# A decoder layer on one core: gate weights one batch ahead, new keys as chunks, two score groups a batch

## The edit

The first five gate tiles (before: three and a half) lie ahead of the sample attention: 8 half tiles over the 32 steps of the prompt attention in place of 4, and a further half tile at its end. SyncE issues the gate weights of a tile one batch earlier, after the keys of the next batch and ahead of the values; VectorE splits them after the transposes and the maxima. New keys become a further chunk (32 rows, padded with zeros to 128) beside the page keys and beside the window keys, so that a batch has two groups of scores (9 and 6 chunks) in place of three groups (4, 4 and 5 chunks) and 32 small matmuls. The queries are first copied as they lie, and spread into their padded form after the prompt attention (VectorE zeroes, ScalarE copies). All keys of batch 0 are fetched during the prompt attention, and 12 of its 13 chunks are transposed there; the other keys of batch 1 but two come after the first scores.

```diff
-        GP = 3
-        for e in (8, 8, 8, 8):
+        GP = 5
+        for e in (4, 4, 4, 4, 4, 4, 4, 4):
...
+        FILL0, FILLS, FILL_LAST = (24, 12, 12), (12, 36, 4, 4, 4), (24, 12)
+        def fill_at(b):
+            return sum(FILL0) + sum(FILLS) * b
+        def ended(lo, hi):
+            return [((48 * GP + 23 + p) // 48, (48 * GP + 23 + p) % 48 // 24) for p in range(24, hi + 1, 24) if p > lo]
         def ends_in(b):
-            return [half_of(i) for i in range(3 * b + 1, min(3 * b + 4, 2 * (15 - GP)))]
+            at = fill_at(b)
+            cuts = (at, at + FILLS[0], at + FILLS[0] + FILLS[1], fill_at(b + 1))
+            return [ended(c, d) for c, d in zip(cuts, cuts[1:])]
+        def tiles_in(b):
+            return [n for part in ends_in(b) for n, hf in part if hf]
...
 # SyncE
+            for ch in range(NPG):
+                sp.dma_start(key_rows(0, ch), page_of(ck_v, page0[ch])).then_inc(k_in[ch], 16)
             gate_weights(3)
...
+            for d in range(NDW):
+                sp.dma_start(key_rows(0, NPG + d), window(sk_v, 0, d)).then_inc(k0_in, 16)
+            fox_values(0, page0, 0, 7)
+            page = page_regs(1)
+            for n in range(5, GP + 3):
+                gate_weights(n)
             sp.wait_ge(at_ok, 32)
-            for ch in range(4, NALL):
+            fox_values(0, page0, 7, NPG)
+            other_values(0)
+            sp.wait_ge(sc_ps, 1)
+            for ch in range(NPG + 3):
                 key(1, ch, page)
-            fox_values(0, page0, 4, NPG)
-            other_values(0)
             following = page_regs(2)
-            for b in range(DB - 1):
-                for n, hf in ends_in(b):
-                    if hf and n + 2 < 16:
+            for b in range(-1, DB - 1):
+                if b >= 0 and b < DB - 2:
+                    for ch in range(NALL):
+                        if ch in (0, NPG):
+                            sp.wait_ge(sc_ps, 2 * (b + 1) + 1 + ch // NPG)
+                        key(b + 2, ch, following)
+                for n in tiles_in(b + 1) if b < DB - 2 else ():
+                    if n + 2 < 16:
                         gate_weights(n + 2)
-                if b < DB - 2:
-                    for ch in range(NALL):
-                        if ch in (0, 4, NPG):
-                            sp.wait_ge(sc_ps, 3 * (b + 1) + 1 + ch // 4)
-                        key(b + 2, ch, following)
...
 # ScalarE
+            for k in range(2):
+                for j in range(2):
+                    nc.scalar.copy(QR[:, k, j, :, :, DS * j:DS * j + DS], Q0[:, k, j]).then_inc(qr_moved, 1)
...
 # VectorE
-            FIRST_KEYS = (19, 22, 23, 26, 27, 30, 31)
+            FIRST_KEYS = (7, 11, 15, 18, 19, 22, 23, 26, 27, 29, 30, 31)
...
+            dve.wait_ge(pt_ps, 2 * NST)
+            V.memset(QR, 0.0).then_inc(qr_zero, 1)
...
             for b in range(DB - 1):
-                splits = [n + 2 if hf else None for n, hf in ends_in(b)]
-                for ch in range(4):
+                early, late, rest = ends_in(b)
+                for ch in range(NPG):
                     keysT(b + 1, ch)
-                if splits[0]:
-                    w_lo(splits[0], splits[0] % 2)
-                for ch in range(4, NALL):
+                if b:
+                    splits_of(ends_in(b - 1)[2])
+                for ch in range(NPG, NALL):
                     keysT(b + 1, ch)
-                if splits[1]:
-                    w_lo(splits[1], splits[1] % 2)
                 recip(b)
                 fox_bias(b + 1)
                 softmax_max(b + 1)
                 out_rows(b)
-                if splits[2]:
-                    w_lo(splits[2], splits[2] % 2)
+                splits_of(early + late)
...
 # TensorE
-                first, n, k, at = ((0, 4, 0, 0), (4, 4, 0, 128), (NPG, NDW, 1, 264))[g]
-                keys = (K0, K0, D0)[g] if b == 0 else (G0, G1, GD)[g]
-                f0 = 4 if b == 0 and g == 1 else 0
+                keys, at = (KX if k == 0 else D0 if b == 0 else GD), (0, 288)[k]
+                n = (1 + NPG, NDW + 1)[k]
                 for e in range(4):
                     for c in range(NPAIR):
                         d = 32 * (4 * c + e)
                         for a in range(4):
-                            x = mm(bank[a][32 * c:32 * c + 8, at:at + 32 * n], queries(k, b, c, e, a),
-                                   keys[32 * a:32 * a + 32, f0:f0 + n, d:d + 32], start=(e == 0), stop=(e == 3))
-                if g == 2:
-                    for k in range(2):
-                        for e in range(4):
-                            for c in range(NPAIR):
-                                d = 32 * (4 * c + e) + DS * b
-                                x = mm(bank[0][32 * c:32 * c + 8, 256 + DS * k:256 + DS * k + DS], queries(k, b, c, e, 0),
-                                       KN[:, k, d:d + DS], start=(e == 0), stop=(e == 3))
+                            x = mm(bank[a][32 * c:32 * c + 8, at:at + 32 * n], QR[32 * a:32 * a + 32, k, e // 2, 2 * c + e % 2, b, :],
+                                   keys[32 * a:32 * a + 32, :, d:d + 32], start=(e == 0), stop=(e == 3))
                 x.then_inc(sc_ps, 1)
...
             for b in range(DB - 1):
-                fill(12)
                 scores(b + 1, 0)
-                fill(12)
+                fill(FILLS[0])
                 scores(b + 1, 1)
-                fill(12)
-                scores(b + 1, 2)
-                fill(16)
+                fill(FILLS[1])
                 outputs(b)
-                fill(8)
                 probs_T(b + 1, 0)
-                fill(4)
+                fill(FILLS[2])
                 probs_T(b + 1, 1)
                 out_rows_T(b)
-                fill(4)
+                fill(FILLS[3])
                 probs_T(b + 1, 2)
-                fill(4)
+                fill(FILLS[4])
                 probs_T(b + 1, 3)
```

More of the change, by code:

```diff
@@ L134, in program @@
         rinv = put([4, 1])
+        KN0 = put([W], cur[0])
+        negcT = put([TP], cur[0], part=8)
+        put([512])
+        KX = put([1 + NPG, W], cur[0])
+        put([512])
         mrow, mneg, rsum, ri = [a[:, 0:2].rearrange("p a b -> p (a b)") for a in (mx, negm, rs, rinv)]
         mxs = put([10], MXat)
-        QR = put([2, 2, NPAIR, 2, DB, 8], cur[0])
-        VnL = [put([W], cur[0] + W * k) for k in range(2)]
-        G0 = put([4, W], cur[0] + 2048)
+        GF = KX[:, 1:]
         xT = put([KT, T])
@@ L166, in program @@
         kT = put([2 * NPAIR, T], Z + 21248)
-        negc = put([H, TP], Z + 12664)
+        negc = put([H, TP], Z + 12544)
         PP = [put([2, TP], Z + at) for at in (2048, 3072, 33024)]
         PTs = put([2, 2, TP], Z + 30976)
-        K0 = put([NPG, W], Z + 12664)
-        D0 = put([NDW, W], Z + 10104)
+        Q0 = put([2, 2, NPAIR * 2, DB, DS], Z + 11184)
+        D0 = put([NDW + 1, W], Z + 12208)
+        V0 = put([3, W], Z + 15360)
         WR = put([4, 1024], Z)
@@ L178, in program @@
         Vn = [put([W], Z + at) for at in (27904, 33640)]
-        G1 = put([4, W], Z + 2048)
-        GD = put([NDW, W], Z + 28416)
+        QR = put([2, 2, NPAIR * 2, DB, 8], Z + 2048)
+        VnL = [put([W], Z + 2048 + W * k) for k in range(2)]
+        GD = put([NDW + 1, W], Z + 28416)
         S1 = put([SCOLS], Z + 31488)
@@ L201, in key_rows @@
         def key_rows(b, ch):
-            if b == 0:
-                return K0[:, ch, :] if ch < NPG else D0[:, ch - NPG, :]
-            return G0[:, ch, :] if ch < 4 else G1[:, ch - 4, :] if ch < NPG else GD[:, ch - NPG, :]
+            if ch < NPG:
+                return GF[:, ch, :]
+            return (D0 if b == 0 else GD)[:, ch - NPG, :]
         def value_rows(b, k, ch):
+            if b == 0 and k == 0 and 4 <= ch < 7:
+                return V0[:, ch - 4, :]
             if b < DB - 1:
@@ L317, in values_in, with queries_flat @@
             return (vf_in, vd_in)[k] if b < DB - 1 else v_last[k]
[L319 to L323, removed]
+        def queries_flat(k):
+            return Q0[:, k].rearrange("p j c b q -> p (j c b q)")
         block = ctx.enter_context(nc.Block())
@@ L409, in _ @@
             gate_weights(2)
[L410 to L414, removed]
             sp.wait_ge(x_moved, 16)
             sp.wait_ge(fT_ps, 1)
-            for ch in range(4):
-                key(1, ch, page)
+            for ch in range(NPG):
+                sp.dma_start(key_rows(0, ch), page_of(ck_v, page0[ch])).then_inc(k_in[ch], 16)
@@ L419, in _ @@
             gate_weights(3)
+            sp.wait_ge(sts, 16 * 4)
+            sp.wait_ge(st_v, 16 * 2)
+            for d in range(3, NDW):
+                key(1, NPG + d, page0)
             gate_weights(4)
             sp.wait_ge(s_mx, 2 * 16)
[L422 to L427, removed]
+            for d in range(NDW):
+                sp.dma_start(key_rows(0, NPG + d), window(sk_v, 0, d)).then_inc(k0_in, 16)
@@ L489, in _ @@
```

(106 more changed lines are left out.)

45 lines of the change are left out of this document (20 added, 25 removed).

## What the kernel has to compute

```python
h  = rmsnorm(x);  z = h @ w_in    # [q_fox k_fox v_fox f_fox q_dsw k_dsw v_dsw g_fox g_dsw]
A  = fox_attention(...)           # logit = q.k/8 + sums of log-sigmoid(f + b_f), causal
B  = dilated_attention(...)       # rotary; distances 0, d, .. 128 d for d in (1, 4, 16)
m  = sigmoid(g_fox) * (A @ w_o_fox) + sigmoid(g_dsw) * (B @ w_o_dsw)
x  = x + m @ w_out
x  = x + swiglu(rmsnorm(x))       # hidden 2816

def fox_sample(q, k_new, v_new, lf_new, pool_k, pool_v, pool_lf, page_table):
    kp = pool_k[page_table].reshape(DB, -1, H, hd)
    vp = pool_v[page_table].reshape(DB, -1, H, hd)
    k_all = jnp.concatenate([kp, k_new], axis=1)
    v_all = jnp.concatenate([vp, v_new], axis=1)
    ...
    s = jnp.einsum('bqhd,bkhd->bhqk', q, k_all) * SCALE
    s = s + c[:, :, P:, None] - c[:, :, None, :]
    s = jnp.where(mask, s, -jnp.inf)
    return jnp.einsum('bhqk,bkhd->bqhd', jax.nn.softmax(s, axis=-1), v_all)
```

## Where the time went without the edit

| | us |
|---|---|
| median of three runs | 1075.29 (1074.46 to 1078.27) |
| the profiled execution | 1077.17, its span 1075.3 |

### One profiled run, no edit

How to read it: one execution, slowest core, us unless ns; L and a number is a source line. 1 busy time by engine, 2 the same in 40 slices (tenths; PEclk the granted TensorE clock), 3 DMA queues, 4 the chain that set the end, 5 groups by cost and what they waited for, 6 DMA issues and landing times.

```text
span 1075.3 us, 26476 instructions
## 1 busy us (share of the span) xinstructions
PE 975.4 (91%) x11206; PEld 872.9 (81%) x11206; DVE 533.1 (50%) x1120; ACT 347.7 (32%) x657; POOL 111.2 (10%) x175
## 2 busy tenths in 40 slices
PE   6999999887777877858779999999999999999998
PEld 5777777555556666646669999999999999999998
DVE  4456871667775425424246645644554555422221
ACT  7445433455532222111226333322222222212111
POOL 2330010120052121101000012000000000000000
PEclk8999999899998898888889999999999999999999
DMA  6866793736435876767746532232223232133331
GB/s 220 320 238 238 256 358 129 234 138 239 162 113 177 277 257 210 234 226 245 244 159 203 140 91 80 86 90 88 88 78 98 78 97 59 33 103 102 97 97 32
DMA packets 152897, 172.36 MB, mean 160 GB/s; under 512 B 11601, under 2 KB 116449, under 8 KB 151905
## 3 DMA queue, kind: packets, MB, share of 16 engines
q1 hardware_dynamic: 141712, 149.76, 43.3%
q10 hardware_dynamic: 6112, 15.05, 4.0%
q0 software_dynamic: 4976, 6.17, 1.8%
HBM read 161.74 MB, written 42.63 MB: 190 GB/s over the span
## 4 chain that ended last, share of the span: by engine, by line
PE 76%; DVE 10%; ACT 5%; issue 5%; SPq 3%; DMA 2%; ACTq 0%
PE bank L1270 40%; PE bank L1324 9%; PE bank L1417 7%; PE bank L1606 4%; PE bank L1505 4%; ACT buffer L746 2%; PE bank L1543 2%; DVE buffer L1068 2%; DMA buffer<-in_w_in 1%; DVE buffer L1083 1%; DVE buffer L1054 1%; PE bank L1468 1%; SPq L388 1%; DVE wqkv_split L918 1%; ACT w_split L691 1%
## 5 line engine op out<-in xcount | busy, mean ns | idle before, releaser
L1270 PE MATMUL bank<-x_split,w_split 128*128 128x272 f32 x2016 | 253.6, 288 | 0.0
L1270 PEld LDWEIGHTS bank<-x_split,w_split 128*128 128x128 f32 x2016 | 253.5, 189 | 0.0
L1041 DVE TENSOR_TENSOR w_split<-buffer,w_split 128x1024 fp32r<-128x1024 f32 x75 | 97.0, 1293 | 142.7 <-ACT w_split L691 140.4
L1324 PE MATMUL bank<-wqkv_split,x_split 128*128 128x512 f32 x576 | 140.9, 403 | 4.7 <-ACT buffer L608 4.2
L1324 PEld LDWEIGHTS bank<-wqkv_split,x_split 128*128 128x128 f32 x576 | 108.8, 191 | 32.2 <-issue 6.9
L1270 PE MATMUL bank<-h_split,wd_split 128*128 128x272 f32 x1056 | 134.1, 288 | 0.0
L1270 PEld LDWEIGHTS bank<-h_split,wd_split 128*128 128x128 f32 x1056 | 132.8, 188 | 0.1
L1417 PE MATMUL bank<-x_split,w_split 128*128 128x272 f32 x720 | 127.5, 322 | 1.6 <-DVE w_split L1041 1.2
L1417 PEld LDWEIGHTS bank<-x_split,w_split 128*128 128x128 f32 x720 | 106.0, 209 | 24.0 <-issue 20.6
L691 ACT CAST w_split<-buffer 128x1024 fp32r<-128x1024 f32 x75 | 78.4, 1046 | 62.8 <-DMA buffer<-in_w_in 25.1
L1505 PE MATMUL bank<-buffer,buffer 32*8 32x128 f32 (+1 forms) x3072 | 51.5, 304 | 43.6 <-DVE buffer L1083 32.2
(11 more groups left out here) (212 smaller groups left out, 1134.7 us busy)
## 6 DMA issues: line engine op xcount, KB each, us to landing
buffer<-in_cache_k_fox SPq DMA_DIRECT2D x64, 256.0 KB, 4.1
buffer<-in_cache_v_fox SPq DMA_DIRECT2D x64, 256.0 KB
buffer<-in_w_in SPq DMA_DIRECT2D x12, 1024.0 KB, 5.8
buffer<-in_w_down SPq DMA_DIRECT2D x16, 704.0 KB, 4.7
buffer<-in_w_gate SPq DMA_DIRECT2D x22, 512.0 KB
buffer<-in_w_up SPq DMA_DIRECT2D x22, 512.0 KB
buffer<-in_state_k_dsw SPq DMA_DIRECT2D x40, 256.0 KB, 4.0
buffer<-in_state_v_dsw SPq DMA_DIRECT2D x40, 256.0 KB
```

What stands on the lines that cost most here:

```text
L1041: V.tensor_tensor(WS[:, s % 2, 1], WR[:, s], WS[:, s % 2, 0].bitcast(f32), ALU.subtract).then_inc(wl_ok, 1)
L1270: x = mm(banks[hf][:, 0:HALF], w(a, e), src[:, b, k, hf * HALF:(hf + 1) * HALF], start=(first and n == 0 and e == 0), stop=(last and n == ...
L1324: x = mm(bank[t][:, :], x_tile(a, 4 * kh + k, t), WQs[:, kh, b, k, :], start=(kh == 0 and n == 0 and k == 0), stop=(kh == 1 and n == 2 and ...
```

## Timing with the edit

The edit saved 5.3% of the run time.

The changed kernel takes 1018.12 us (median of 4 runs, 1016.24 to 1020.91) where the kernel before takes 1075.36 us: a ratio of 0.9465, with an interval of 0.9437 to 0.9494. That is 57 us less, outside the range forecast and 2.4 times the gain.

What follows compares the result with a forecast made beforehand. The prediction took transfers to bound the sample batches at 27 us each; -31 us there, +8 prompt attention and +2 query spreading gave about -21 to -25 us, so 1051 us, range 1028 to 1068.

Steps and rivals of the forecast that it cites:

- the waits of 32 us for key transposes: Sample batches: TensorE's 32.2 us of waits for VectorE's key transposes mostly go with earlier gate weights and later splits.
- about 55 us less in the stage: Sample batches: TensorE sheds waits, 16.5 us of gate matmuls and the small new-key matmuls; perhaps 8 us come back.
- the 10.4 us ahead of the small matmuls: Sample batches: 10.4 us of issue before the small new-key matmuls goes, with their 7.6 us of busy time.
- transfers become the limit at 27 us a batch: Sample batches: 7.5 MB a batch sets the pace at 27 us, about 216 us for the stage instead of 247.
- the 28 us at 263 GB/s: Sample batches: time to transfer a batch's 7.5 MB at the rate seen at a share of 0.81.
- The full-share figure of 23 us: Sample batches: time to transfer a batch's 7.5 MB at full share, 23 us.
- the prompt attention 8 us longer: Prompt attention: 13 us of added matmuls into 19 us of gaps, plus two splits and five transposes, cost 8 us.
- 2 us more for spreading the queries: Queries spread late, after the prompt attention: 2 us added.
- The sum: Whole kernel: -31 for the sample stage, +8 prompt attention, +2 queries, given as about -21 to -25 us.

## Afterwards

### Why the prediction was wrong

**The main cause of the measured outcome** is the change to fewer and wider score matmuls, with the new keys as a chunk of them. With the three groups and the small new-key matmuls put back alone, the changed kernel took 1079.0 us against 1018.1, and 1075.4 before the change: without it, nothing is left of the gain. The number that shows how is TensorE's idle time at issue (it waits for nothing that the profile shows) in the sample attention, 21.4 us before, 4.6 us after, 45.5 us with them put back; a further 21.1 us of what putting them back cost are TensorE's busy time. In these gaps TensorE waits for instructions. With the short matmuls put back they lie 256 or about 381 matmuls apart, and each of the 16 of over 0.9 us ends 1.2 to 1.6 us after a packet of 256 instructions has been fetched (72 packets before, 60 after, 72 put back). The Trainium skill says in "Runtime: NRT & Kernel Launch", section "Instruction fetch mechanics", that an engine's instructions are refilled in blocks of 256, and that crossing a block is mostly hidden; the trace agrees on the block, and here the crossing was not hidden: gaps of up to 5.0 us.

How much of the 57 us is due to each way in which the short matmuls cost time is not shown. With gate matmuls put between them the gaps were 19.2 us and the kernel still took 1064.3 us. Read from the two profiles, the 66.1 us that the stage lost between before and after are about 30.2 us of busy time, 17.7 us of gaps at issue, 12.2 us of waits for key transposes and 6.5 us of waits for ScalarE.

**Forecast: the waits of 32 us for key transposes would mostly go, because gate weights come earlier.** The wait was read rightly, but it was not the whole of the gain. With the weights issued one batch ahead, alone, the kernel before took 1049.4 us: 27 us less, the waits 32.2 to 7.0 us. In the changed kernel the waits fell only to 20.0 us: each batch now waits about 3 us for its transposes, which start behind the batch's output rows and a split. There the early issue is not what counts: with the weights one batch late again the changed kernel took 1020.0 us, no measurable difference. The likely reason is that the split now stands behind the transposes, so that either half of the cure is enough; no run moved the split alone, so this is argued and not shown.

**Forecast: TensorE has about 55 us less in the stage.** Close: the stage shrank by 66.1 us, 258.0 to 191.9. But the parts were counted otherwise: of the gaps at issue the 10.4 us ahead of the small matmuls were counted, not the 11.0 us ahead of the others; the 8 us of waits for ScalarE, of which under 2 us are left, were not counted, and the clock was left out. After its 10.3 us of idle time at 398 us, TensorE ran for 5.6 us at a granted clock of 0.50, the lower of its two levels, 1.2 GHz, and 12 gate matmuls took 3.09 us; later in the same batch 12 took 1.78 us. So a wait costs more than its own length. With the small matmuls put back, and their gaps, the same 481 gate matmuls took 85.8 us in place of 71.9.

**Forecast: transfers become the limit at 27 us a batch, and take back most of the 55.** This is the step that failed: it made of 55 us less for TensorE a stage only 31 us shorter, where the stage became 66.1 us shorter. A batch of the changed kernel took 23.8 us at 324 GB/s and a share of 0.99, and no wait of TensorE's ended with a transfer. The 27 us stood near the 28 us at 263 GB/s, a rate at which the DMA engines were busy for a share of 0.81 and TensorE was itself waiting for part of the time: over the whole stage they moved 222 GB/s before, 249 with the weights early alone, and 288 after. The full-share figure of 23 us, which stood beside it, was the better bound: 263 GB/s at a share of 0.81 make 325 at full share. What sets the 23.8 us now was not tried in the changed kernel. The chain of work that ended last, from 337 to 480 us, holds matmuls, key transposes, output rows and splits, and no transfer; but at a share of 0.99 transfers have little left to give.

**Forecast: the prompt attention 8 us longer, and 2 us more for spreading the queries.** The first sample score came 5.3 us later, so this was put too high by about half. With the two gate tiles back in the sample attention the prompt attention ended only 1.4 us earlier, so 96 matmuls, about 12.9 us of busy time, had gone into its gaps almost free; the kernel as a whole took 12 us longer with them back.

**The sum** was 21 to 25 us of gain (its terms add to 21, and the time forecast takes 24) and should have been 66 less 5: 61 us of the two profiled spans, 57 us of the medians. The effects of the parts do not add up: 27 us for early weights (in the kernel before), 12 us for the moved tiles and 61 us for the wide matmuls (both in the changed kernel) make 100. The short matmuls have longer gaps in the changed kernel than they had before, 45.5 us in place of 21.4. There the two groups of page keys follow each other without gate matmuls between them; with gate matmuls put between the short ones the gaps were 19.2 us. So the 61 us are what the wide matmuls are worth in the new order of work, and not what they would have gained in the kernel before, which was not tried.

### What to carry to other kernels

Idle time at "issue" in the middle of a run of short matmuls can be a wait for instructions: count the matmuls from gap to gap, and where they come near steps of 128, try fewer and wider matmuls, even if more columns, zeros among them, are computed. A transfer rate seen in a stage that waits for something else is no bound for the stage without that wait; scale it to a full share first. And price a wait of TensorE with the slow clock that can follow it: here 12 matmuls behind a wait of 10.3 us took 3.09 us in place of 1.78.

### What the runs showed of the hardware that was not expected

- With the short matmuls put back, gaps at issue come 256 or about 381 matmuls with their weight loads apart, last up to 5.0 us, end 1.2 to 1.6 us after a 16384-byte instruction packet, and shorten by only a quarter (45.5 to 34.4 us) when the core moves 158 in place of 220 GB/s.
- Wider matmuls of 32 rows are cheap: the score matmuls of all batches took 53.9 us for 480 columns a batch after the change, and 51.5 us and 7.6 us for the 416 columns and the small new-key ones before. Where the granted clock was 0.96 in both, it was 49.6 us (the changed kernel with two gate tiles back) against 49.2 and 7.6 us (the kernel before with the weights early).
- Gate matmuls over all 128 rows, six at a time between 32-row ones, took 1.01 us, 0.168 us each, and 0.131 us each in a run of 36 (4.72 us in the changed kernel): by an estimate from the two, 0.124 us a matmul and 0.27 us once for each run, part of which is the length of its last matmul.
- In a batch of the changed kernel the DMA engines were busy for a share of 0.99, at 324 GB/s, and none of TensorE's waits ended with a transfer.
